# Decoder step with expert retrieval: gathers of 32 tokens by four slots, v sums on four column tiles

**Profiler page.** One profiled execution on the slowest core, in us unless ns is written; L12 is line 12 of the kernel. 1 busy time (PEld: TensorE's weight loads), 2 busy tenths in 40 slices (PEclk: granted clock), 3 DMA queues, 4 the chain that ended last, 5 costly groups with the idle time before them and its releaser, 6 DMA issues.

```text
span 3630.0 us, 38663 instructions
## 1 busy us (share of the span) xinstructions
PE 2533.4 (70%) x11488; PEld 1410.5 (39%) x11488; DVE 2275.5 (63%) x5446; ACT 797.1 (22%) x2035; POOL 2297.9 (63%) x2068
## 2 busy tenths in 40 slices
PE   7457765778753878877565988866667777776765
PEld 6336443545431444444222544433234333332421
DVE  2484576555788456656887466568863555554784
ACT  1111311232111113331112233221111222221111
POOL 0164754565555677777776666666766777767774
PEclk9778887889876889988787999978766888888777
DMA  5398997978987999999999998999989999999998
GB/s 229 116 345 331 393 368 268 363 285 319 371 294 240 346 411 358 372 384 410 399 378 340 401 377 297 350 387 376 402 331 390 373 396 394 394 375 398 411 395 321
DMA packets 368615, 1278.40 MB, mean 352 GB/s; under 512 B 59308, under 2 KB 77910, under 8 KB 353048
## 3 DMA queue, kind: packets, MB, share of 16 engines
q0 software_dynamic: 297216, 1082.26, 78.5%
q1 hardware_dynamic: 62324, 168.67, 12.2%
q10 hardware_dynamic: 8868, 25.00, 2.1%
HBM read 1262.31 MB, written 13.48 MB: 351 GB/s over the span
## 4 chain that ended last, share of the span: by engine, by line
DVE 38%; PE 28%; DMA 15%; issue 8%; ACT 6%; POOL 3%; SPq 2%; DVEq 0%; ACTq 0%; POOLq 0%
DVE u_ring L1563 15%; PE acc L873 8%; DMA u_ring<-in_expert_u,pick_cur 7%; PE front L572 6%; PE front L751 3%; DVE si_u L1440 3%; DMA v_ring<-in_expert_v,pick_cur 2%; DVE sv L1439 2%; DVE work L1440 2%; POOL u_ring L1680 2%; DMA work<-in_cache_krope 2%; DVE work L1439 2%; PE front L698 2%; ACT diag L1125 2%; PE front L721 1%
## 5 line engine op out<-in xcount | busy, mean ns | idle before, releaser
L873 PE MATMUL acc<-v_ring,diag 128*64 128x512 f32 x4096 | 1184.1, 728 | 654.0 <-ACT diag L1125 486.2
L1680 POOL DMA_INDIRECT v_ring<-in_expert_v,pick_cur x1024 | 1141.2, 1114 | 690.1 <-PE acc L873 428.9
L1680 POOL DMA_INDIRECT u_ring<-in_expert_u,pick_cur x1024 | 1141.0, 1114 | 608.5 <-issue 294.7
L1563 DVE CUSTOM_DVE_ANT_0 u_ring<-u_ring,xn_cur 128x1024 f32<-128x1024 f32 x1024 | 1213.1, 1223 | 400.9 <-DMA u_ring<-in_expert_u,pick_cur 379.5
L873 PEld LDWEIGHTS acc<-v_ring,diag 128*64 128x64 f32 x4096 | 352.1, 167 | 1359.1 <-issue 719.6
L1118 ACT ACTIVATE gelu<-dots 128x4 f32<-128x4 f32 x256 | 52.7, 206 | 1833.8 <-DVE dots L1563 1833.3
L572 PE MATMUL front<-work,w_ring 128*128 128x256 f32 (+4 forms) x1520 | 308.9, 346 | 31.1 <-DMA w_ring<-in_w_pieces 14.0
L1125 ACT ACTIVATE diag<-ident,wgt 128x64 f32<-128x64 f32 x1024 | 269.2, 334 | 174.9 <-DVE wgt L1569 156.3
L572 PE MATMUL front<-mo,w_ring 128*128 128x256 f32 (+4 forms) x1520 | 299.7, 339 | 0.0
L572 PEld LDWEIGHTS front<-work,w_ring 128*128 128x128 f32 (+1 forms) x1520 | 252.2, 204 | 86.7 <-issue 35.7
L572 PEld LDWEIGHTS front<-mo,w_ring 128*128 128x128 f32 (+1 forms) x1520 | 254.6, 203 | 23.1
(11 more groups left out here) (257 smaller groups left out, 2342.8 us busy)
## 6 DMA issues: line engine op xcount, KB each, us to landing
w_ring<-in_w_pieces SPq DMA_DIRECT2D x110, 1024.0 KB, 8.2
u_ring<-in_expert_u,pick_cur POOLq DMA_INDIRECT x1024, 9.1
v_ring<-in_expert_v,pick_cur POOLq DMA_INDIRECT x1024, 8.8
v_ring<-in_w_pieces SPq DMA_DIRECT2D x10, 1024.0 KB, 11.2
x_t<-in_x_prompt SPq DMA_DIRECT2D x16, 512.0 KB
work<-in_cache_ckv SPq DMA_DIRECT2D x64, 128.0 KB, 16.9
xn_cur<-scratch ACTq DMA_DIRECT2D x14, 512.0 KB, 9.7
w_ring<-in_w_pieces SPq DMA_DIRECT2D x6, 768.0 KB, 8.5
```

Of the source, the lines that this page charges most:

```text
L873: last = nc.tensor.matmul(acc[rows, half, :], diag[:, s % RING, :], v_ring[:, s % RING, half * 512:half * 512 + 512], start=(s < 2), stop= ...
L1563: v.tensor_tensor_reduce(u_ring[:, slot, :], u_ring[:, slot, :], xn2_cur[:, block_of(r), :], 1.0, 0.0, ALU.mult, ALU.add, dots[:, g * G + ...
L1680: pool.indirect_dma_start(ring[:, slot, :], None, a[table][0], bass.IndirectOffsetOnAxis(ap=pick, axis=0)).then_inc(loaded[slot], 16)
```

**Timings so far.**

| | before |
|---|---|
| time, median of 3 runs | 3636.76 us (3634.92 to 3637.93) |
| profiled execution: its own time, its span | 3631.78 us, 3630.0 us |
| TensorE matmul busy | 2533.4 us (70%) |
| TensorE weight load busy | 1410.5 us (39%) |
| VectorE busy | 2275.5 us (63%) |
| ScalarE busy | 797.1 us (22%) |
| GpSimd busy | 2297.9 us (63%) |
| mean granted TensorE clock | 0.826 |
| bytes moved, mean rate | 1278.40 MB, 352 GB/s |
| dynamic queue of the gathers, share of 16 DMA engines | 78.5% |

**Task.**

```python
def peer_block(x, w_query, sub_keys, expert_u, expert_v):
    t = x.shape[0]
    q = (x @ w_query).reshape(t, PEER_HEADS, 2, PEER_DK // 2)
    s = jnp.einsum('thcd,ckd->thck', q, sub_keys)
    sv, si = lax.top_k(s, PEER_TOPK)
    cand = (sv[:, :, 0, :, None] + sv[:, :, 1, None, :]).reshape(t, PEER_HEADS, PEER_TOPK * PEER_TOPK)
    cidx = (si[:, :, 0, :, None] * PEER_KEYS + si[:, :, 1, None, :]).reshape(t, PEER_HEADS, PEER_TOPK * PEER_TOPK)
    top_s, pos = lax.top_k(cand, PEER_TOPK)
    experts = jnp.take_along_axis(cidx, pos, axis=-1)
    g = jax.nn.softmax(top_s, axis=-1)
    u = expert_u[experts]          # t x 128 rows of 1024 floats
    v = expert_v[experts]          # t x 128 rows of 1024 floats
    a = jax.nn.gelu(jnp.einsum('td,thkd->thk', x, u), approximate=False)
    return jnp.einsum('thk,thkd->td', g * a, v)

# prompt, per tile of 128 tokens:
xp = xp + mix_out(attention, convolution)
xp = xp + peer_block(rmsnorm(xp), ...)
y_prompt = rmsnorm(xp, g_final)
```

**Change tried.**

- A gather fetches four slots for 32 tokens. Weights (diag) are 128 x 32, and the four slots of a group are summed on four column tiles of 32. The waits for the four slots stand ahead of all eight matmuls of the group.
- xn2_cur has four rows per partition and is loaded by four transfers instead of two, for the first tile too.
- The indices and gates of a selection are rearranged by small matmuls with slices of the identity (a new stage, spread), then by two VectorE operations, instead of eight VectorE copies.
- VectorE masks only the diagonal 128 keys of the attention scores; ScalarE copies the others after that. ScalarE also copies the turned normed rows.
- x1 is kept in x_t, whose next load waits until x1 is stored and normed; buffers become smaller or share space. COST, which places the stages, has new values. ahead_of_sums names the rule for how many stages of a group precede its sums.

```diff
-HB = P // 2
+BLOCKS = 4
+HB = P // BLOCKS
 def block_of(s):
-    return s % 2
+    return s % BLOCKS
-COST = {"norm": 5, "turn": 3, "z_in": 5, "z_gate": 6, "latent": 5, "latent_norm": 8, "conv": 7, "kv_rows": 2, "q_proj": 6, "q_latent": 4,
-        "head": 10, "attn": 3, "mix_norm": 10, "mix_out": 4, "ffn_norm": 7, "ffn_turn": 3, "query": 8, "tops": 6.5, "select": 10, "pages": 8,
-        "sample_picks": 3}
+COST = {"norm": 4.5, "turn": 3, "z_in": 3, "z_gate": 4, "latent": 4, "latent_norm": 7, "conv": 4, "kv_rows": 2, "q_proj": 4, "q_latent": 4,
+        "head": 7, "attn": 3, "mix_norm": 9, "mix_out": 3, "ffn_norm": 6, "ffn_turn": 2.5, "query": 7.5, "tops": 6.5, "select": 9, "spread": 2, "pages": 7,
+        "sample_picks": 2}
...
+def ahead_of_sums(stages):
+    return 1 if has_pages(stages) else len(stages)
...
                 elif i == 0:
                     sp.wait_ge(on.kv_normed, u + 1)
                 else:
-                    sp.wait_ge(on.x1_kept, f)
+                    sp.wait_ge(on.x1_stored, f * 16)
+                    sp.wait_ge(on.xn2_made, f)
...
             def v_group(it, g):
                 if g == 0:
                     after(pe, on.acc_free, it)
-                for r in range(0, G, 2):
-                    for s in (g * G + r, g * G + r + 1):
-                        pe.wait_ge(on.diag_made, it * SLOTS + s + 1)
-                        pe.wait_ge(v_loaded[s % RING], (it * (SLOTS // RING) + s // RING + 1) * 16)
-                    for half in range(2):
-                        for s in (g * G + r, g * G + r + 1):
-                            rows = slice(block_of(s) * HB, block_of(s) * HB + HB)
-                            last = nc.tensor.matmul(acc[rows, half, :], diag[:, s % RING, :],
-                                                    v_ring[:, s % RING, half * 512:half * 512 + 512],
-                                                    start=(s < 2), stop=(s >= SLOTS - 2))
-                            if half:
-                                last.then_inc(on.v_free, 1)
+                slots = range(g * G, (g + 1) * G)
+                for s in slots:
+                    pe.wait_ge(on.diag_made, it * SLOTS + s + 1)
+                    pe.wait_ge(v_loaded[s % RING], (it * (SLOTS // RING) + s // RING + 1) * 16)
+                for half in range(2):
+                    for s in slots:
+                        rows = slice(block_of(s) * HB, block_of(s) * HB + HB)
+                        last = nc.tensor.matmul(acc[rows, half, :], diag[:, s % RING, :],
+                                                v_ring[:, s % RING, half * 512:half * 512 + 512],
+                                                start=(s < BLOCKS), stop=(s >= SLOTS - BLOCKS))
+                        if half:
+                            last.then_inc(on.v_free, 1)
+
+            def spread(u, part, i):
+                h0, h1 = parts_of(u)[part]
+                first, n = head_place(u, i, h0) * TOPK, (h1 - h0) * TOPK
+                pe.wait_ge(on.picked, selected(u, part, i))
+                for t, src in enumerate((gate_next, pick_next)):
+                    for b in range(BLOCKS):
+                        for k in range(BLOCKS):
+                            c0 = t * 256 + b * (n // BLOCKS)
+                            last = nc.tensor.matmul(F[2][k * HB:(k + 1) * HB, c0:c0 + n // BLOCKS], ident[:, b * HB:(b + 1) * HB],
+                                                    src[:, first + k:first + n:BLOCKS], start=True, stop=True)
+                last.then_inc(on.spread_made, 1)
...
+                        if f:    # ScalarE, head
+                            act.wait_ge(on.scores_masked, f * H + h + 1)
+                            for half in range(2):
+                                w = min(4, max(0, f - 4 * half)) * P
+                                if w:
+                                    last = nc.scalar.copy(W[0][:, half * 512:half * 512 + w], F[half][:, 0:w])
+                            last.then_inc(on.scores_kept, 1)
...
-                for i in range(2):
-                    act.dma_start(xn2_cur[i * HB:(i + 1) * HB, :, :], a["scratch"][columns(it)].rearrange("(j p) d -> p j d", j=2))\
+                for k in range(BLOCKS):
+                    act.dma_start(xn2_cur[k * HB:(k + 1) * HB, :, :], a["scratch"][columns(it)].rearrange("(b t) d -> t b d", b=BLOCKS))\
                         .then_inc(on.xn2_loaded, 16)
...
-                for half in range(2):    # VectorE, head_start
-                    w = key_blocks(f, half) * P
-                    if w:
-                        last = v.scalar_tensor_tensor(out=W[0][:, half * 512:half * 512 + w], in0=low_keys[:, 0:w],
-                                                      scalar=small_col(C_LIM + half), in1=F[half][:, 0:w], op0=ALU.add, op1=ALU.min)
-                last.then_inc(on.scores_masked, 1)
+                v.scalar_tensor_tensor(out=W[0][:, f * P:(f + 1) * P], in0=low_keys[:, :], scalar=q_limit[:, 0:1],
+                                       in1=F[f // 4][:, f % 4 * P:(f % 4 + 1) * P], op0=ALU.add, op1=ALU.min).then_inc(on.scores_masked, 1)
                 dve.wait_ge(on.scores_masked, n + 1)
+                if f:
+                    dve.wait_ge(on.scores_kept, n + 1 - H)
...
-                    own(spread_blocks(gate_bufs[buf], gate_next, h0 * TOPK, first * TOPK, n * TOPK))
-                    spread_blocks(pick_bufs[buf], pick_next, h0 * TOPK, first * TOPK, n * TOPK).then_inc(on.picks_moved, 1)
+            def spread(own, u, part, i):
+                dve.wait_ge(on.spread_made, selected(u, part, i))
+                by_block = [F[2][:, c0:c0 + n].rearrange("p (b q) -> p q b", b=BLOCKS) for c0 in (0, 256)]
+                own(v.tensor_copy(gate_bufs[buf][:, cols].rearrange("p (q b) -> p q b", b=BLOCKS), by_block[0]))
+                v.tensor_scalar(pick_bufs[buf][:, cols].rearrange("p (q b) -> p q b", b=BLOCKS), by_block[1], 0.25, None, ALU.add)\
+                    .then_inc(on.picks_moved, 1)
```

More of the change, by code:

```diff
@@ L142, in pick_stages @@
         stages += [("query", h + 1)] + [("tops", h)] * (n - 1)
-    return stages + [("select", (part, i)) for i in range(n)]
+    for i in range(n):
+        stages += [("select", (part, i))] + ([("spread", (part, i))] if u != SAMPLE else [])
+    return stages
 def front_of(u):
@@ L200, in of_unit, with has_pages @@
     return [(u, name, n) for name, n in stages]
+def has_pages(stages):
+    return any(name == "pages" for u, name, n in stages)
+def ahead_of_sums(stages):
+    return 1 if has_pages(stages) else len(stages)
 PLAN = make_plan([(0, 26, of_unit(0, rest_of(0)) + of_unit(1, front_of(1) + rest_of(1))),
@@ L345, in page_rows @@
             return prompt_keys[n // TILES][:, n % TILES, :]
-        pages_T = rows_next[:, :, :].rearrange("p a b -> p (a b)")[:, 0:3 * 512].rearrange("p (c k) -> p c k", c=3)
-        SPREAD = [W[0], W[1], W[2], W[3], W[4], mix_raw, o_lat, x_t[:, :]]
-        score_rows = low_keys[0:3 * SB * H, :]
+        pages_T = [x_t[:, 0:512], x_t[:, 512:1024], rows_next[0:ROPE, 0:512]]
+        SPREAD = [W[0], W[1], W[2], W[3], W[4], mix_raw, o_lat, xn2_next]
+        flat_z = z_ext[:, :, :].rearrange("p c t -> p (c t)")
+        score_rows = flat_z[0:3 * SB * H, KV:KV + 512]
         COLS_SCORES, COLS_SUMS, COLS_VALUES = 256, 256, 384
-        value_rows = z_ext[:, :, :].rearrange("p c t -> p (c t)")[:, 0:KV]
+        value_rows = flat_z[:, 0:KV]
         stage_uk, stage_sub = u_ring[:, 0, :], u_ring[:, 1, 0:2 * KEYS]
         stage_vec, stage_state = u_ring[0:VEC_ROWS, 2, 0:P], u_ring[0:2 * SB, 3, 0:CW]
-        all_rows = rows_next[:, :, :].rearrange("p a b -> p (a b)")
-        q_lat = all_rows[:, D:2 * D].rearrange("p (c h t) -> p c h t", c=2, h=H)
-        q_lat_s = all_rows[:, 3 * 512:3 * 512 + 2 * H * SB].rearrange("p (c h t) -> p c h t", c=2, h=H)
+        q_lat = rows_next[:, :].rearrange("p (c h t) -> p c h t", c=2, h=H)
+        q_lat_s = rows_next[:, 512:512 + 2 * H * SB].rearrange("p (c h t) -> p c h t", c=2, h=H)
         q_ro_flat = q_ro[:, :, :].rearrange("p h t -> p (h t)")
@@ L435, in load_x @@
                 if what == "norm" and i == 0:
-                    after(sp, on.x1_kept, f)
+                    after(sp, on.x1_stored, f * 16)
+                    after(sp, on.xn2_made, f)
                 elif what == "norm":
@@ L926, in stage @@
                         query_start(u, n)
+                elif name == "spread":
+                    spread(u, *n)
                 elif name == "sample_picks":
@@ L932, in tile @@
                 for g, stages in enumerate(PLAN[it]):
-                    ahead = 1 if has_pages(stages) else len(stages)
+                    ahead = ahead_of_sums(stages)
                     for s in stages[:ahead]:
@@ L1091, in stage @@
                         act.wait_ge(on.x1_kept, f + 1)
-                        act.dma_start(a["scratch_x1"][columns(f)], x1_next).then_inc(on.x1_stored, 16)
```

(60 more changed lines are left out.)

78 lines of the change are left out of this document (37 added, 41 removed).

**Predicted.** It took DMA engines and, elsewhere, partly TensorE's sums as alternating limits. Gains of 100 and 15 us against losses of 24, 20 and 20 us were given as net about 60 us less: 3575 us, range 3470 to 3670.

**Outcome.** Change in run time: +0.53%.

| | before | after |
|---|---|---|
| time, median | 3633.11 us | 3651.44 us |
| ratio to before, 95% interval | | 1.0053 [1.0038, 1.0068] |
| profiled execution, span | 3630.0 us | 3657.9 us |
| TensorE matmul busy | 2533.4 us | 2168.3 us |
| VectorE busy | 2275.5 us | 2227.4 us |

The kernel became about 19 us slower (0.53%), although TensorE has 365 us less to do. The v sums alone went from 1184.1 us to 732.2 us.

What follows compares the result with a forecast made beforehand.

Steps and rivals of the forecast that it cites:

- 100 and 15 us gained: Shorter v sums on four column tiles counted as 100 us; masks, copies and block moves taken off VectorE perhaps another 15 us.
- 24, 20 and 20 us lost: Extra xn_cur loads 24 us, their later landing at seven tile edges perhaps 20 us, spread and x1 in x_t together 20 us.
- its terms for these rows: Loading xn_cur: 9.4 MB more, 24 us at 386 GB/s, and later landing at seven tile edges, perhaps 20 us.
- about 1.7 us for a group of four slots: In the v sums on TensorE: if a record's cost is per instruction, a group falls from 3.58 us to about 1.7 us.
- the forecast's other branch: In the v sums: if the rate is per column, 107 ns for 256 equals 224 ns for 512, and nothing is gained.
- half of the 290 us: The sums stand for 8% of the chain of waits, about 290 us; half, some 150 us, leaves it; 100 us counted.
- the limit of the stretch around this tile: In the stretch from 1575 us the DMA engines are busy 0.99 of the time and move 386 GB/s.
- 24 us of bytes: The xn_cur loads go from 14 to 32 of 512 KB, 9.4 MB more, costing 24 us at 386 GB/s.
- 20 us because four loads land later than two: At each tile edge four xn_cur loads land later than two, which take 9.7 us: perhaps 20 us over seven edges.
- 20 us together: TensorE waits for VectorE's selection 17 times at the spread, and x1 in x_t delays the next x load: estimated 20 us.
- The 15 us counted for work taken off VectorE: Masks, copies and block moves taken off VectorE give perhaps another 15 us.

**Why the prediction was wrong.**

It forecast 60 us less and the kernel took 19 us more (3651.44 us against 3633.11, ratio 1.0053 [1.0038, 1.0068]). The forecast's own terms, 100 and 15 us gained against 24, 20 and 20 us lost, add up to 51 us, not 60. The main cause of the outcome is that the shorter sums bought far less than forecast, an estimated 50 us, while the next tile's normed rows, twice as many bytes at an edge where the dots wait for them, cost 42 us. With half of those rows left out the same kernel took 3608.5 us, 0.64% faster than before: some 23 us gained, where the forecast without its terms for these rows would give 95.

- **The length of a group of sums came out nearly right by luck.** The forecast took about 1.7 us for a group of four slots on four column tiles, on the assumption that a matmul record costs the same for 512 columns as for 256. Its measure was a group of 32 records of 256 columns that took 3.44 us; but that group ran at a granted clock of 0.50 for most of its time (1.2 GHz), and the sums that it was set against at 1.00 (2.4 GHz). At 1.00 the same matmuls take 1.86 us. The changed sums, 16 records of 512 columns at 1.00, take 1.93 us: the cost goes by columns, and the forecast's other branch (by columns, so nothing gained) was wrong for the same reason. The sums as a whole went from 1184.1 to 732.2 us of busy time, less than the 3.58 to 1.93 us of one group at full clock: a group that came 11.69 us after the last matmul was granted half the clock at first and took 3.42 us. The Trainium skill (TensorE: Matmul & The Clock Gate, section "Why this matters for your kernels") lists a gain for matmuls with few weight columns whose outputs land on different column groups; the trace agrees, with 179 ns of busy time a record against 289 ns.
- **What that time is worth was misread; this is the step that failed.** The forecast took half of the 290 us that the sums had in the chain of waits as 150 us off the end, and counted 100 us. Running every sum twice added 470 us of busy time and 54 us of run time, so by the same share, an estimate, the 452 us saved are worth some 50 us. The chain of one execution shows what ended last, not what comes next when that is shortened: here the landing of v gathers rose from 2% to 9% of the chain as the sums fell from 8% to 5%.
- **The hidden limit was GpSimd's issue in some tiles, and not in others.** In the fourth tile (382 us) GpSimd spent 366 us issuing 256 gathers; a memset of 139 ns ahead of each lengthened that tile by 31 us, the eighth by 21 and three others by 12 to 14, while all its sums run twice lengthened the fourth by 4.5 us. In the second and the fifth tile (509 and 440 us) the same memset added nothing, since GpSimd waits there for TensorE and VectorE. The forecast had named the DMA engines as the limit of the stretch around this tile, from their busy share of 0.99. With v rows of half the width, 271 MB less, the fourth tile of the changed kernel stayed as it was (382.8 us) while the share fell from 1.01 to 0.87; in the kernel before, the tile at the same place became 5% shorter (406.3 to 385.9 us). As a whole the changed kernel gained 2.4% and the kernel before 2.0%, so the reading holds for a small part at most. The Trainium skill (Perfetto Trace Analysis, section "What 'DMA-bound' means") counts an issuing engine whose track is solid with DMA slices as one of the ways to be bound by DMA; the trace agrees for this tile, where gathers of 0.94 us follow each other with 0.30 us between, and took 289 us in all with whole rows and 291 us with halved ones.
- **The price of the normed rows was right in sum by luck, and wrong in its parts.** Forecast were 24 us of bytes and 20 us because four loads land later than two, 44 us; measured 42 us. With still four loads, of half the size, all 42 us were gone, and loading the missing bytes in the middle of the tiles returned only about 9 us. So about 33 us come from loading that much at the edge.
- **The smaller terms.** The forecast gave the spread (the small matmuls that rearrange indices and gates) and the reuse of x_t for x1 20 us together. With x1 in a buffer of its own, on top of the halved rows, nothing changed (0.9938 against 0.9936). With each spread placed a group later the kernel took 3646.9 us, about 9 us less, at the border of what can be told. The 15 us counted for work taken off VectorE (2275.5 to 2227.4 us busy) were not tested alone.
- **What stays open.** 50 us gained, 42 us and some 9 us lost would leave the time as it was; it is 19 us higher. With the sums run twice, about as long as before the change, the kernel was some 73 us slower than before, which leaves about the same 20 us beside the 42 and the 9. Which of the new places of the stages, the wait for all four slots ahead of their sums, ScalarE's copies behind the mask, or the lower clock holds them wasn't tried. The clock has a visible price: the projections' matmuls, as many and of the same shapes, took 633.0 us of busy time against 608.6 us.

**What to carry to other kernels.**

Before counting a saving on the engine that ends the chain, read per stretch which engine is never idle for another's sake, the issue of transfers included: there a shorter consumer only waits longer. Compare the lengths of two groups of matmuls only at the same granted clock. To price a saving without building it, run the same work twice and see how much of the added busy time reaches the end. Wherever a layout doubles what must be loaded at a point where nothing runs ahead, price the place by itself: here it cost an estimated 33 us, and the same bytes elsewhere about 9 us.

**What the runs showed of the hardware.**

DMA engines that read as 0.99 busy were not what set the time: with a fifth of the bytes gone the kernel before became only 2.0% faster, and moved 283 GB/s instead of 352. The time that GpSimd takes to issue gathers did not depend on their bytes: 289.4 us in the fourth tile of the changed kernel with whole rows, 291.5 us in the same tile with v rows of half the width.

With TensorE's sums shorter, its mean granted clock fell from 0.826 to 0.747, and where it waits most (1575 to 2000 us) from 0.81 to 0.67. So a sum that comes after a wait gives part of its gain back. Windows of the changed kernel around two groups of sums (PE, PEld, DVE, ACT, POOL busy us, then clock, DMA share, GB/s):

```profile
1704.00:1706.00 2.00, 2.00 (x18) 0.42 (x16) 1.66 (x8) 0.59 (x1) 1.39 (x3) 1.00 1.04 412
...
1718.00:1720.00 2.00, 2.00 (x12) 0.49 (x11) 1.78 (x7) 0.00 (x0) 1.57 (x2) 0.50 1.03 412
```

The group at 1704 us follows projections without a gap, is granted 1.00 (2.4 GHz) and takes 1.93 us. The one that starts at 1717.85 us, after an idle of 11.69 us, is granted 0.50 (1.2 GHz) at first and takes 3.42 us, which is nearly the 3.58 us of a group in the kernel before at 1.00.

The cost of a record on four column tiles goes by its columns, once the clock is the same. In the kernel before, the page values (sums over cached rows, 32 records of 256 columns) have groups of different lengths in the chain, two of them here (start us, us, what), and the windows tell the clock of each, and that of the sums at 3240 us:

```profile
2954.63 1.86 PE front L830 x32
...
3236.07 3.44 PE front L830 x32
```

```profile
2954.56:2956.49 1.93, 1.93 (x34) 1.00 (x34) 1.93 (x4) 0.00 (x0) 1.86 (x1) 1.00 1.03 410
3237.00:3238.00 1.00, 1.00 (x16) 0.45 (x12) 0.00 (x0) 0.00 (x0) 0.35 (x1) 0.50 1.00 410
3240.05:3243.63 3.58, 3.58 (x19) 1.06 (x20) 0.00 (x0) 1.33 (x5) 0.94 (x1) 1.00 1.02 409
```

At 1.00 they take 1.86 us for as many columns in all as the 16 records of 512 columns that take 1.93 us in the changed kernel.

The gain of the four column tiles does not hang on the order: 738.0 us of sums with the two halves of a slot back to back, 732.2 us with the four slots of a half in a row.
